# More row dots in three stretches of a hybrid decoder trunk, and a wait for a small load moved

**Profiler page.** The page is one execution under the profiler, slowest core; times in us unless marked ns, Lnnn a source line. Parts: engine busy times, 40 slices in busy tenths (PEclk is TensorE's granted clock), DMA queues, the critical chain, the costliest instruction groups (busy, mean ns, idle before and its releaser), DMA issues. The chain is left out here.

```text
span 3382.5 us, 30691 instructions
## 1 busy us (share of the span) xinstructions
PE 2290.0 (68%) x10632; PEld 1302.9 (39%) x10632; DVE 1978.7 (58%) x4625; ACT 351.0 (10%) x657; POOL 1974.2 (58%) x2053
## 2 busy tenths in 40 slices
PE   4889917886857787997847777899756700670176
PEld 3869905355611375334611365333641100110011
DVE  6758996237794477218794386313879089109800
ACT  1221002001200211111200211111110000000000
POOL 0001565664567655676567664475657777777675
PEclk8988558998979987897979988698879955895599
DMA  8646999997999999999999999599999999999998
GB/s 337 222 176 220 409 409 348 409 409 304 408 383 393 377 409 402 352 409 407 407 362 390 380 409 400 192 409 355 392 409 367 397 410 410 409 409 409 409 409 355
DMA packets 347315, 1257.73 MB, mean 372 GB/s; under 512 B 38288, under 2 KB 40592, under 8 KB 347168
## 3 DMA queue, kind: packets, MB, share of 16 engines
q0 software_dynamic: 294912, 1073.87, 80.9%
q1 hardware_dynamic: 52256, 181.94, 14.2%
HBM read 1253.57 MB, written 2.10 MB: 371 GB/s over the span
## 5 line engine op out<-in xcount | busy, mean ns | idle before, releaser
L1591 POOL DMA_INDIRECT ring<-in_u,idx x1024 | 968.6, 946 | 959.7 <-DVE dots L883 478.7
L883 DVE CUSTOM_DVE_ANT_0 ring<-ring,h_now 128x1024 f32<-128x1024 f32 x976 | 1163.2, 1218 | 320.3 <-DMA ring<-in_u,idx 300.4
L351 PE MATMUL acc<-ring,spread 128*32 128x512 f32 x4096 | 935.4, 611 | 526.6 <-DMA ring<-in_v,idx_by_k 523.4
L1591 POOL DMA_INDIRECT ring<-in_v,idx_by_k x1024 | 1002.0, 978 | 426.2 <-issue 234.4
L351 PEld LDWEIGHTS acc<-ring,spread 128*32 128x32 f32 x4096 | 218.6, 110 | 1147.0 <-issue 1136.1
L437 PE MATMUL bank<-hT,wring 128*128 128x256 f32 x2048 | 459.4, 386 | 0.0
L437 PEld LDWEIGHTS bank<-hT,wring 128*128 128x128 f32 x2048 | 393.7, 194 | 64.8 <-issue 10.9
L1255 DVE TENSOR_REDUCE f_nm<-bank 128x1 f32<-128x128 f32 (+3 forms) x64 | 31.3, 491 | 329.8 <-PE bank L676 329.7
L883 DVE CUSTOM_DVE_ANT_0 ring<-ring,htok 128x1024 f32<-128x1024 f32 x48 | 57.4, 1224 | 273.2 <-DMA ring<-in_u,idx 272.4
L1409 ACT ACTIVATE tmp<-bank 128x256 f32<-128x256 f32 (+3 forms) x212 | 92.4, 436 | 492.2 <-PE bank L437 388.4
L365 PE MATMUL h_now<-const,acts 128*128 128x128 f32 x8 | 3.4, 426 | 204.2 <-DVE acts L890 204.2
(11 more groups left out here) (203 smaller groups left out, 2053.3 us busy)
## 6 DMA issues: line engine op xcount, KB each, us to landing
wring<-in_wt SPq DMA_DIRECT2D x260, 512.0 KB
ring<-in_mt SPq DMA_DIRECT2D x76, 512.0 KB, 6.6
ring<-in_u,idx POOLq DMA_INDIRECT x1024, 13.3
ring<-in_v,idx_by_k POOLq DMA_INDIRECT x1024, 8.7
xT<-in_xt SPq DMA_DIRECT2D x1, 2048.0 KB, 8.6
out_xt<-xT SPq DMA_DIRECT2D x2, 1024.0 KB, 10.3
htok<-in_crow SPq DMA_DIRECT2D x1, 512.0 KB, 9.4
tmp<-in_masks SPq DMA_DIRECT2D x1, 512.0 KB, 14.9
```

Source lines behind the costliest of these rows:

```text
L351: mm = pe.matmul(acc[g * QUAD:(g + 1) * QUAD, c], spread[:, g, t * QUAD:(t + 1) * QUAD], ring[:, slot_of(s, i), 512 * c:512 * (c + 1)], st ...
L883: dve.tensor_tensor_reduce(u, u, h, 1.0, 0.0, ALU.mult, ALU.add, dots[:, b % 2, k:k + 1]).then_inc(sem["dot_ready"], 1)
L1591: pool.indirect_dma_start(ring[:, slot_of(s, i)], None, table, bass.IndirectOffsetOnAxis(ap=rows, axis=0))\
```

**Timings so far.**

- Median of 3 runs: 3387.78 us
- Profiled execution: 3384.33 us, span 3382.5 us
- PE (TensorE matmul) busy: 2290.0 us (68%)
- DVE (VectorE) busy: 1978.7 us (58%)
- POOL (GpSimd, issues the gathers) busy: 1974.2 us (58%)
- ACT (ScalarE) busy: 351.0 us (10%)
- DMA: 1257.73 MB, mean 372 GB/s
- of it the gathers: 1073.87 MB, 80.9% of 16 engines' span
- VectorE idle before its dots, until a gathered U row set landed: 300.4 us
- VectorE idle before the attention's maxima, until the scores: 329.7 us

**Computes.**

```python
for layer in range(2):
    sh1, sc1, g1, sh2, sc2, g2 = split(c @ mod_w[layer] + mod_b[layer], 6)
    h = rms(x) * (1 + sc1) + sh1
    x = x + g1 * (gla_mixer(h) if layer == 0 else fox_mixer(h, shared_k, shared_v, shared_cum))
    h = rms(x) * (1 + sc2) + sh2
    x = x + g2 * peer(h)

def gla_mixer(h):            # 4 heads, decayed state; then, per head:
    o = rms(o) * o_norm * silu(g)
    return o @ w_out

def fox_mixer(h, k, v, cum): # 16 heads of 64, causal
    s = q @ k.T * scale + cum[q] - cum[k]
    return (softmax(mask(s)) @ v * sigmoid(g)) @ w_out

def peer(h):                 # 8 heads, 16 experts each = 128 rows per token
    idx, gate = top16_of_product_keys(h @ w_q, sub_keys)
    a = gelu(sum(h * U[idx]))            # U, V: 16384 rows of 1024
    return sum(gate * a * V[idx])
```

**Patch.** Between `weave` calls of the attention, while the next step is a U step, the credit is 0.6, 0.6 and 0.5 times the number of 128-key blocks (at least 2), in place of 1.0, 1.0 and 0.9. A new `fill_dots` takes steps only while they are U steps; three are taken before the squares of the GLA mixer's norm are awaited and one after its means. TensorE no longer waits for the columns' load at its start but in `mods`, which reads it; that load goes out after 8 of the first rows instead of 12, and the constants' load goes ahead of `c`'s.

```diff
-            def weave(us):
+            def weave(us, dots_us=None):
+                if dots_us and begun[0] < window[1] and STEPS[begun[0]][0] == "U":
+                    us = dots_us
                 credit[0] += us
                 while begun[0] < window[1] and credit[0] >= pace[STEPS[begun[0]][0]]:
                     ...
+            def fill_dots(steps):
+                for _ in range(steps):
+                    if begun[0] < window[1] and STEPS[begun[0]][0] == "U":
+                        step(begun[0])
@@ gla
                 fill_gap(1)
+                fill_dots(3)
                 pe.wait_ge(sem["sqo_ready"], g + 1)
...
                 fill_gap(1)
+                fill_dots(1)
                 pe.wait_ge(sem["rno_ready"], g + 1)
@@ mods
+                pe.wait_ge(sem["col_loaded"], 16)
                 b = bank("mod_pe", 3)
@@ fox
-                    weave(1.0)
+                    long = TBH * hf + min(u, len(units) - 1) // FOX_H + 1
+                    weave(1.0, 0.6 * max(long, 2))
                     if u < len(units):
                         turn(u)
-                    weave(1.0)
+                    weave(1.0, 0.6 * max(long, 2))
                     if u:
                         mix(u - 1)
-                    weave(0.9)
+                    weave(0.9, 0.5 * max(long, 2))
@@ start of TensorE
             pe.wait_ge(sem["const_loaded"], 16)
-            pe.wait_ge(sem["col_loaded"], 16)
@@ first loads
-            sp.dma_start(c_row, crow).then_inc(sem["c_loaded"], 16)
             sp.dma_start(const[:], consts).then_inc(sem["const_loaded"], 16)
-            for d in range(NSLOT):
+            sp.dma_start(c_row, crow).then_inc(sem["c_loaded"], 16)
+            for d in range(8):
                 mods(d)
             sp.dma_start(col[:], cols).then_inc(sem["col_loaded"], 16)
+            for d in range(8, NSLOT):
+                mods(d)
```

More of the change, by code:

```diff
@@ L744, in _ @@
             sp.dma_start(xT[:], xt.rearrange("(c p) t -> p c t", p=P)).then_inc(sem["x_loaded"], 16)
+            sp.dma_start(const[:], consts).then_inc(sem["const_loaded"], 16)
             sp.dma_start(c_row, crow).then_inc(sem["c_loaded"], 16)
-            sp.dma_start(const[:], consts).then_inc(sem["const_loaded"], 16)
-            for d in range(NSLOT):
+            for d in range(8):
                 mods(d)
             sp.dma_start(col[:], cols).then_inc(sem["col_loaded"], 16)
+            for d in range(8, NSLOT):
+                mods(d)
             sp.dma_start(wsmall[:].rearrange("p a c n -> p (a c n)"), small).then_inc(sem["small_loaded"], 16)
```

**Forecast.** DMA engines were taken to bound the kernel, so only their idle stretches could yield time. Opening 10, norm 8, second half's attention 17 and first half's 2 made 37 off 3388, giving 3351; predicted 3352 us, range 3336 to 3371.

**After the run.** New time over old: 0.9849, so faster.

The changed kernel takes 3336.72 us, the median of 4 runs (3330.59 to 3341.89), against 3387.07 us of the kernel before beside it: 50 us less, ratio 0.9849 with a 95% interval of 0.9835 to 0.9863. The profiled execution is the slowest of the four, 3341.89 us with a span of 3340.0 us.

The account below looks back on a forecast made before the run.

Parts of the forecast that it names:

- The premise that every window of gathers outlasts the stage beside it: Whole kernel: each window of gathers lasts longer than the stage beside it, so transfer work put into holes comes off the end.
- The dots before the turn to value rows: Second half's attention: dots ahead of the value rows take about 35 us instead of 60, a gain of 22 us.
- The wait at the turn: Second half's attention, at the switch from dots to value rows: the 15.30 us wait stays in part.
- There VectorE sets the pace and 5 us go back: Last heads of second half's attention: three steps each, 6.9 us of dots beside 1.5 us of own work, lose 5 us.
- The slower end that was feared: Late in the attention: six dots per head delay maxima, some twelve heads take 4 us more, 3400 us; slower 0.03.
- That the extra dots fit into a head's wait: Second half's attention: extra steps' 2.3 us per head fit in VectorE's 4.06 us wait for the scores.
- The first half's attention, 2 us: First half's attention: a hole of about 7 us, with a small rise in credit, gives 2 us.
- The norm's chain, 8 us: Mixer's norm: four more steps, 10 us of transfers, start inside a hole of about 19 us idle; gain 8 us.
- The opening, 10 us: Kernel's start: without TensorE's wait for the columns, work begins about 12 us earlier, 2 perhaps lost; gain 10 us.
- the attention's 19 us: Both halves' attention: net 17 us from the second half and 2 us from the first.

**Why the prediction was right or wrong.**

Forecast were 3352 us and a gain of 36 us; measured were 3336.72 us and 50 us. The direction and the way the gain comes about held: the work and the bytes are the same, and the time that fell out is that of stretches in which the DMA engines stood still. The time lies at the very bottom of the range, as one premise failed (that the gathers always outlast the stage beside them), one effect had the wrong sign (the last heads of the attention), and two terms were too small. The chance of 0.94 was given to "faster". The fall of 1.5% is clear of noise, but with a bound of 2% for "faster" it is "same", which got 0.03, and so is the 1.1% that was forecast: chances and forecast didn't go together.

**The main cause.** The attention of the second half, where TensorE now lets more steps of row dots pass in each head. With the attention's new credits alone the kernel took 3361.33 us against 3387.59, 26.3 us less, the largest of the three parts (11.8 us for the opening alone, 17.5 us for the norm's steps alone; they add to 55.6, and together give 50). It is a net of a gain and a loss: in the traces of the kernels before and after, 39 us of idle transfers before and at the turn from dots to value rows became 12, and 10 us in the last heads became 2, so 35 us were gained there, and 24.5 us came back as a new hole ahead of the last window of gathers.

These holes alone leave 10 us. By the ends of the windows the whole change gained 19 us in its trace from the start of the second half's attention to the end. Of the 9 us between, 4 are the stretch from 2480 to 2580, whose share rose from 0.99 to 1.03; the rest isn't placed. Traces of two executions differ by such amounts where the kernels are the same, up to 6.6 us here, so the sizes rest on the medians, and the traces show the places.

**The premise that every window of gathers outlasts the stage beside it** failed for the third of the four windows (the one beside the second half's attention and the last routing), and the loss that followed had no term in the sum. The steps that are left then decide. The dots taken early leave value steps to stand between the last routing's projections, eight row sets to a projection instead of three, and VectorE's top-16 search started at 2580.64 instead of 2517.16. The window's value rows were all issued 41 us before the routing was done; twelve row sets of the next block then filled the ring, and no slot came free while VectorE was at the routing and made no dots. GpSimd paused for 27.55 us, and the DMA share was 0.16 from 2660 to 2680. When the credit of value steps beside those projections was cut from 3.5 to 1.6, in the changed kernel and with nothing else altered, that stretch read 1.03 and the time was 3319.25 us. So some 17 us of what the change could bring was lost there.

**The dots before the turn to value rows, a gain of 22 us,** was too small a term: 27 us of idle time went (39 to 12). Part of it is that the idle time before was read as 35 us, against a full share of 1.00; against the 1.03 of full stretches it is 39.

**The wait at the turn, said to stay in part**, mostly went. GpSimd's longest wait for TensorE's value steps in the attention was 15.30 us before and 5.2 after. Three dot steps of the next block stand ahead of the turn; at 2.2 steps a head they pass sooner, and from the start of the gelu to the transposition of the weights it was 10.7 us before (2159.7 to 2170.4) and 5.3 after (2113.9 to 2119.2).

**"There VectorE sets the pace and 5 us go back"**, said of the last heads, was wrong in sign: 8 us were gained. Heads there took 7.3 to 9.2 us, and VectorE was busy for 75 of the 80 us from 2280 to 2360, but the transfers stayed at a share of 1.01 (2250 to 2350; 0.92 from 2340 to 2360). That the 12 slots of the ring carried them over is my reading; no run here has another number of slots. With the old credits for the last 16 heads the same stretch had 28 us idle and the whole kernel took 3338.9 us: without these dots the routing is early again and the gain lost. The slower end that was feared, heads 4 us longer each and 3400 us, didn't come: before, heads beside dots took up to 9.1 us there, and those beside value rows 9.7.

**That the extra dots fit into a head's wait** held. VectorE waited 4.06 us for the scores in four of eight heads before (1.8 to 2.9 us in the others) and 1.78 us after, and the head still took 7.4 us:

```profile
2102.51 0.56 DVE L1268 TENSOR_REDUCE f_nm<-bank 128x1 f32<-128x384 f32 x1 [1.78 <-PE bank L687]
...
2109.94 0.56 DVE L1268 TENSOR_REDUCE f_nm<-bank 128x1 f32<-128x384 f32 x1 [1.77 <-PE bank L687]
```

**The first half's attention, 2 us**, showed nothing in its hole: 8.0 us idle before, 7.6 after. The window beside it gained 4 us in the trace, which is within what two traces differ by.

**The norm's chain, 8 us**, was too small a term. With its four steps alone the kernel took 3370.09 us, 17.5 us less (interval of the ratio 0.9927 to 0.9961, so 13 to 25 us). Its trace shows the hole shrink by 11 us, and the rest isn't explained.

**The opening, 10 us**, held: 11.8 us alone (ratio 0.9952 to 0.9975). Of the 12.2 us by which the modulation was ready earlier, 8.3 were left at the first gather in the trace.

What failed in the sum is thus: the attention's 19 us against 26 alone, and the norm's 8 against 17.5. The attention's was not small for want of a loss. Its gains (35 us in the trace, against 22 forecast for the second half) were larger than I read, and covered a loss of 24.5 us that I had not seen, where I had taken off 5 us elsewhere. That the time still fell within the range is in part luck, as the missed gain and the missed loss stand against each other.

The Trainium skill, Perfetto Trace Analysis, Optimization Strategy, says that where a kernel has several regimes one may interleave them, and to look for the gaps on the engine that sets the pace and for what blocks it. The traces here agree: the gaps on the DMA engines, 39 and 20 us in sum before, are what the change took out in part, and the one of 24.5 us that it made is found in the same way.

**What to carry to other kernels.**

Where a transfer-bound kernel shares out its background work by credits, count the idle time of the transfers hole by hole, and after each change count it over the whole kernel: work taken early in one stage is missing, or has become work of another kind, in a later one. Price a background step for the stage's own progress, not only for what it costs its engine: a value step costs TensorE little, but four of them hold the next projection back by the time of eight row sets (12.5 us a projection here). And look at who frees the ring's slots: once the value rows are used up, a stage in which VectorE makes no dots can have only one ring's fill of transfers beside it, twelve row sets here. In the last eight heads, where VectorE was nearly full, the transfers nearly kept up all the same.

**What the hardware showed.**

The gathers moved 409 to 413 GB/s in full stretches, with rows of 4 KB from tables in memory. The Trainium skill, DMA: Bandwidth & Descriptors, Where 436 GB/s comes from, gives about 358 GB/s, a stack's 716 GB/s over its two cores, as what binds transfers between memory and SBUF for one core. This kernel runs on one core, and it had more than that in every full stretch; the measurement decides.

TensorE's granted clock was 0.50 in the attention's stretches beside dots (2080 to 2120 after) and 1.00 beside value rows (2140 to 2160), which are the levels of 1.2 and 2.4 GHz. In the place of the new hole it didn't set the time: with fewer value steps beside the last projections the clock was 0.50 from 2660 to 2680 as well, and the DMA share 1.03. What it costs in the attention's heads beside dots no run here shows.
